# Masks, b_s rows and rope rows made on the chip, and early stores held back, in a hybrid gMLP and attention decoder step on eight cores

### Which function is being tuned?

```python
h = rms_norm(x, g_mix)
z = h @ w_in                          # u | v | q | k | v | gate_A | gate_B
q, k = rotary(q, pos), rotary(k, pos) # x1*cos - x2*sin, x2*cos + x1*sin
y_a = gelu(u) * (tril(w_s) @ layer_norm(gelu(v)) + b_s)   # chunks of 128, 8 heads
s = where(diff >= 0 and diff <= 128 and (block > 0 or j >= T), q @ k.T / 8, -inf)
y_b = sink_softmax(s) @ v
x = x + (sigmoid(ga) * (y_a @ w_pa) + sigmoid(gb) * (y_b @ w_pb)) @ w_o
z = rms_norm(x, g_ffn) @ w_up         # (1024, 6144)
c = conv_b + causal depthwise conv(z, width 3)
x = x + (gelu(c[:, :3072]) * c[:, 3072:]) @ w_down
y = rms_norm(x, g_final)              # also returned: last keys, values, gMLP and conv rows
```

### What was edited?

The rope table comes as 32 rows of cos and sin; ScalarE makes the other 96 rows and the signs. The mask `band` is no longer loaded: GpSimd makes it from zeros with two `affine_select` and an addition of a loaded column, `seen`. b_s comes as one row and is broadcast over the partitions by GpSimd. The rows of `lnv` and b_s are issued from ScalarE's queue. SyncE waits until the last weight chunk has landed before it issues the stores that stood behind its load.

```diff
--- before.py
+++ after.py
@@ -70,12 +70,12 @@
-N_ATT = 2 * P + 2 * HEADS + P + P + 1
-N_GM = HEADS * P + 4 * T
+N_ATT = 2 + 2 * HEADS + P + P + 1
+BSN = 4 * T
 N_CONV = NPAIR * 2 * 4 + NPAIR * 2 * 2
-def build(nc, x_own, x_prev, w_first, w_all, cols, rope, lnv, att_rows, gm_rows, att_ex, ws_ex, conv_rows,
+def build(nc, x_own, x_prev, w_first, w_all, cols, rope, lnv, bs_row, att_rows, gm_rows, att_ex, ws_ex, conv_rows,
           y, k_prompt, v_prompt, gm_prompt, gm_sample, k_sample, v_sample, v_new, conv_new):
     def sb(name, shape, dt=F32):
@@ -100,10 +100,11 @@
     Vt = sb("Vt", [P, TK])
     V2, VE = sb("V2", [P, 2, P]), sb("VE", [EX, P])
     attsb, attE = sb("attsb", [P, N_ATT]), sb("attE", [ER, T + P + 2])
-    band = attsb[:, 0:2 * P]
-    snk = attsb[:, 2 * P:2 * P + 2 * HEADS].rearrange("p (a h) -> p a h", a=2)
-    Vc = attsb[:, 2 * P + 2 * HEADS:3 * P + 2 * HEADS]
-    Kc = attsb[:, 3 * P + 2 * HEADS:N_ATT]
+    band = sb("band", [P, 2 * P])
+    seen = attsb[:, 0:2]
+    snk = attsb[:, 2:2 + 2 * HEADS].rearrange("p (a h) -> p a h", a=2)
+    Vc = attsb[:, 2 + 2 * HEADS:2 + P + 2 * HEADS]
+    Kc = attsb[:, 2 + P + 2 * HEADS:N_ATT]
     bandE, snE = attE[:, 0:T + P], attE[:, T + P:T + P + 2]
     Qz, Pe = sb("Qz", [P, EX, HEADS]), sb("Pe", [ER, T + P])
     PTe, PTx = sb("PTe", [P, 2, ER]), sb("PTx", [EX, ER])
@@ -146,10 +147,12 @@
     PT = at("PT", [P, KVH, 2, GRP * P], R_A + size(16, P))
     R_B = R_A + size(32, P)
     lnvb = at("lnvb", [P, 2, GMW], R_B)
-    gmsb = at("gmsb", [P, N_GM], R_B + size(2, GMW))
-    ws = gmsb[:, 0:HEADS * P].rearrange("p (h t) -> p h t", h=HEADS)
-    bs = gmsb[:, HEADS * P:N_GM].rearrange("p (a t) -> p a t", a=4)
+    ws = at("ws", [P, HEADS, P], R_B + size(2, GMW))
     R_C = R_B + size(2, GMW) + size(HEADS, P)
+    bs = at("bs", [P, 4, T], R_C)
+    bsrow = at("bsrow", [1, 2 * BSN], R_A + size(KT, TK))
+    assert R_A + size(KT, TK) + size(2 * BSN) <= R_B
     gvT, U, YA = (at(n, [P, 4, T], R_C + i * size(4, T)) for i, n in ((1, "gvT"), (2, "U"), (3, "YA")))
     MGh, MGl = (at(n, [P, KT, T], R_A + i * size(KT, T), F16) for i, n in enumerate(("MGh", "MGl")))
     G = at("G", [P, NPAIR, T], R_A)
@@ -176,6 +179,8 @@
     cols_in, rope_in, att_in, attE_in = sem("cols_in"), sem("rope_in"), sem("att_in"), sem("attE_in")
     lnv_in, gm_in, wsE_in, conv_in = sem("lnv_in"), sem("gm_in"), sem("wsE_in"), sem("conv_in")
     eye_one, eye_set, lnv_rdy = sem("eye_one"), sem("eye_set"), sem("lnv_rdy")
+    bs_in, bs_odd, bs_rdy, bd_zero, bd_rdy, rope_rdy = (
+        sem("bs_in"), sem("bs_odd"), sem("bs_rdy"), sem("bd_zero"), sem("bd_rdy"), sem("rope_rdy"))
     stored = sem("stored")
     w0_in = sem("w0_in")
@@ -265,20 +270,21 @@
         load_w(1)
         load_w(2)
         sp.dma_start(Xp[:, :, :], x_prev).then_inc(x_in[2], 16)
-        sp.dma_start(ropesb[:, :, :], rope).then_inc(rope_in, 16)
+        sp.dma_start(ropesb[0:32, :, :], rope).then_inc(rope_in, 16)
         load_w(3)
         sp.dma_start(attsb[:, :], att_rows).then_inc(att_in, 16)
         sp.dma_start(attE[:, :], att_ex).then_inc(attE_in, 16)
         load_w(4)
-        sp.dma_start(lnrow[:, :], lnv).then_inc(lnv_in, 16)
         for c in range(5, 11):
             load_w(c)
-        sp.dma_start(gmsb[:, :], gm_rows).then_inc(gm_in, 16)
+        sp.dma_start(ws[:, :, :], gm_rows).then_inc(gm_in, 16)
         sp.dma_start(wsE[:, :, :], ws_ex).then_inc(wsE_in, 16)
         load_w(11)
         sp.dma_start(convsb[:, :], conv_rows).then_inc(conv_in, 16)
         for c in range(12, CHUNKS):
             load_w(c)
+        sp.wait_ge(w_in[(CHUNKS - 1) % NW], 16 * ((CHUNKS - 1) // NW + 1))
         sp.wait_ge(k_rdy, 1)
         sp.dma_start(k_prompt, K[:, 0:P]).then_inc(stored, 16)
         sp.wait_ge(v_ev, 1)
@@ -329,6 +335,8 @@
             A(Hh[:, :, :], H[:, :, :], ACT.Copy, scale=X_UP).then_inc(h_hi, 1)
         act.dma_start(colsb[:, :, :], cols).then_inc(cols_in, 16)
+        act.dma_start(lnrow[:, :], lnv).then_inc(lnv_in, 16)
+        act.dma_start(bsrow[:, :], bs_row).then_inc(bs_in, 16)
         for i in range(2):
             act.wait_ge(x_in[i], 16)
@@ -336,6 +344,15 @@
         norm_root(1, slice(0, T))
         act.wait_ge(x_in[2], 16)
         A(sq1[:, :, T:TK], Xp[:, :, :], ACT.Square).then_inc(sq_done, 1)
+        act.wait_ge(rope_in, 16)
+        A(ropesb[32:64, :, :], ropesb[0:32, :, :], ACT.Copy)
+        A(ropesb[96:128, :, :], ropesb[0:32, :, :], ACT.Copy)
+        A(ropesb[64:96, 0, :], ropesb[0:32, 0, :], ACT.Copy)
+        A(ropesb[64:96, 1, :], ropesb[0:32, 1, :], ACT.Copy, scale=-1.0).then_inc(rope_rdy, 1)
+        act.wait_ge(rope_rdy, 1)
+        A(ropesb[0:32, 1, :], ropesb[0:32, 1, :], ACT.Copy, scale=-1.0).then_inc(rope_rdy, 1)
         norm_root(2, slice(T, TK))
@@ -387,6 +404,8 @@
         def probs(g):
             act.wait_ge(pt_done, g + 1)
+            if g == 0:
+                act.wait_ge(bs_rdy, 1)
             A(PT[:, g, :, :], PS[:, 1 + 2 * g:3 + 2 * g, :], ACT.Copy).then_inc(pt_rdy, 1)
         def attended():
@@ -474,7 +493,26 @@
         nc.gpsimd.affine_select(out=ident[:, :], in_=ident[:, :], compare_op=ALU.is_equal, fill=0.0, base=0,
                                 pattern=[[-1, P]], channel_multiplier=1).then_inc(eye_set, 1)
         pool.wait_ge(lnv_in, 16)
-        nc.gpsimd.partition_broadcast(lnvb[:, :, :].rearrange("p a c -> p (a c)"), lnrow[:, :]).then_inc(lnv_rdy, 1)
+        nc.gpsimd.partition_broadcast(lnvb[:, :, :].rearrange("p a c -> p (a c)"), lnrow[:, :])\
+            .then_inc(lnv_rdy, 1)
+        pool.wait_ge(bs_in, 16)
+        nc.gpsimd.partition_broadcast(bs[:, :, :].rearrange("p a t -> p (a t)"), bsrow[:, BSN:])\
+            .then_inc(bs_odd, 1)
+        nc.gpsimd.memset(band[:, :], 0.0).then_inc(bd_zero, 1)
+        pool.wait_ge(bs_odd, 1)
+        nc.gpsimd.partition_broadcast(bs[0:HD, :, :].rearrange("p a t -> p (a t)"),
+                                      bsrow[:, 0:BSN], channels=HD).then_inc(bs_rdy, 1)
+        pool.wait_ge(bd_zero, 1)
+        nc.gpsimd.affine_select(out=band[:, 0:P], in_=band[:, 0:P], compare_op=ALU.is_ge, fill=MASKED, base=0,
+                                pattern=[[-1, P]], channel_multiplier=1).then_inc(bd_rdy, 1)
+        pool.wait_ge(att_in, 16)
+        nc.gpsimd.tensor_scalar(band[:, P:2 * P], band[:, P:2 * P], 1.0, seen[:, 1:2], ALU.mult, ALU.add)\
+            .then_inc(bd_zero, 1)
+        pool.wait_ge(bd_zero, 2)
+        nc.gpsimd.affine_select(out=band[:, P:2 * P], in_=band[:, P:2 * P], compare_op=ALU.is_ge, fill=MASKED, base=0,
+                                pattern=[[1, P]], channel_multiplier=-1).then_inc(bd_rdy, 1)
         pool.wait_ge(gm_in, 16)
         nc.gpsimd.affine_select(out=ws[:, :, :], in_=ws[:, :, :], compare_op=ALU.is_ge, fill=0.0, base=0,
                                 pattern=[[0, HEADS], [1, P]], channel_multiplier=-1).then_inc(tri_done, 1)
@@ -561,7 +599,7 @@
         norm_rstd(2, slice(T, TK))
-        dve.wait_ge(rope_in, 16)
+        dve.wait_ge(rope_rdy, 2)
         link(TT(ropesb[:, :, :], ropesb[:, :, :], rstd[:, :].unsqueeze(1).broadcast_to([P, 2, TK]), ALU.mult))
         cos, sin = (ropesb[:, i:i + 1, 0:T].broadcast_to([P, GRP, T]) for i in range(2))
         dve.wait_ge(q_swap, 1)
@@ -592,6 +630,7 @@
         dve.wait_ge(attE_in, 16)
+        dve.wait_ge(bd_rdy, 2)
         link(TS(snk[:, 0, :], snk[:, 0, :], -1.0, None, ALU.mult))
         link(TS(snE[:, 0:1], snE[:, 0:1], -1.0, None, ALU.mult))
         for g in range(KVH):
@@ -656,7 +695,7 @@
         split_lo(GATE_LO_SPLITS[4])
-        dve.wait_ge(gm_in, 16)
+        dve.wait_ge(bs_rdy, 1)
         dve.wait_ge(mix_done, 1)
         TT(YA[:, :, 0:P], PS[:, 3, :].rearrange("p (a t) -> p a t", a=4), bs[:, :, 0:P], ALU.add)
         TT(YA[:, :, P:T], PS[:, 5, 0:4 * EX].rearrange("p (a t) -> p a t", a=4), bs[:, :, P:T], ALU.add)\
@@ -1060,14 +1099,13 @@
     half = HD // 2
     inv = (10000.0 ** (-np.arange(half) / half)).astype(f)
-    i = np.arange(P)
     w_s, b_s, sinks = a["w_s"][0], a["b_s"][0], a["sinks"][0]
     ws_ex = np.zeros((EX, HEADS, EX), f)
     for s in range(HALO):
         for t in range(s, HALO):
             ws_ex[s, :, t] = w_s[:, t, s]
     ws_ex[HALO, :, HALO] = w_s[:, 0, 0]
-    bs = np.concatenate([b_s, b_s[:, 0:HALO], b_s[:, 0:1]], axis=1)
+    bs = np.concatenate([b_s, b_s[:, 0:HALO], b_s[:, 0:1]], axis=1).reshape(4, 2, T).transpose(1, 0, 2)
     mask_ex = np.full((EX, HEADS, T + P), MASKED, f)
     for e in range(HALO):
         mask_ex[e, :, e:P + e + 1] = 0
@@ -1077,10 +1115,8 @@
     xp = a["x_prompt"][0]
     shared = {
         "w_first": w_all[0].reshape(P, 2, CH // 2).transpose(1, 0, 2), "w_all": w_all[1:], "cols": cols,
-        "lnv": np.concatenate([a["ln_v_g"][0], a["ln_v_b"][0]])[None],
-        "gm_rows": np.concatenate([
-            w_s.transpose(2, 0, 1).reshape(P, HEADS * P),
```

(14 more changed lines are left out.)

### Where does the old version spend its time?

One profiled execution on the slowest core, in us unless ns is written; L12 is line 12 of the kernel. 1 busy time (PEld: TensorE's weight loads), 2 busy tenths in 40 slices (PEclk: granted clock), 3 DMA queues, 4 the chain that ended last, 5 costly groups with the idle time before them and its releaser, 6 DMA issues.

```text
span 223.2 us, 6309 instructions; the slowest of 8 cores (218.8 to 223.2 us)
## 1 busy us (share of the span) xinstructions
PE 205.9 (92%) x2688; PEld 199.4 (89%) x2688; DVE 187.1 (84%) x357; ACT 154.9 (69%) x248; POOL 29.8 (13%) x56
## 2 busy tenths in 40 slices
PE   7679999998897999999999999998999997999970
PEld 7579898998597899999999999998999996999960
DVE  2436899899997978897899969999988999898754
ACT  3301696999676557526598689999987995887540
POOL 1000200022000000000012411515444121000000
PEclk9999999999999999999999999999999999999997
DMA  6999999999999999999999999999999999996002
GB/s 156 280 308 317 332 351 313 333 323 350 286 345 329 335 336 330 322 304 283 320 333 301 330 327 345 338 326 324 342 329 329 330 317 341 316 338 216 8 0 96
DMA packets 11021, 66.07 MB, mean 296 GB/s; under 512 B 1365, under 2 KB 2158, under 8 KB 3568
## 3 DMA queue, kind: packets, MB, share of 16 engines
q1 hardware_dynamic: 10848, 65.65, 90.1%
q10 hardware_dynamic: 144, 0.01, 0.0%
HBM read 64.44 MB, written 1.21 MB: 294 GB/s over the span
## 4 chain that ended last, share of the span: by engine, by line
PE 43%; DVE 24%; DMA 23%; issue 5%; ACT 2%; SPq 1%; DVEq 0%; ACTq 0%
PE PS L800 17%; DMA W<-in_every 16%; DVE Wl L504 11%; PE PS L805 8%; PE PS L807 8%; PE PS L806 8%; DMA Xp<-in_every 7%; DVE cc L744 3%; PE PS L869 1%; ACT Wh L316 1%; DVE ssum L559 1%; DVE Gl L755 1%; DVE H L555 1%; ACT cc L437 1%; DVE G L750 1%
## 5 line engine op out<-in xcount | busy, mean ns | idle before, releaser
L504 DVE SCALAR_TENSOR_TENSOR Wl<-W,Wh 128x2048 f16<-128x2048 f32 x40 | 91.1, 2284 | 4.5 <-ACT Wh L316 4.5
L316 ACT ACTIVATE Wh<-W 128x2048 f16<-128x2048 f32 x40 | 75.7, 1904 | 16.4 <-DMA W<-in_every 16.3
L800 PE MATMUL PS<-H,W 128*128 128x131 f32 (+1 forms) x608 | 72.4, 276 | 3.4 <-DMA W<-in_every 3.0
L800 PEld LDWEIGHTS PS<-H,W 128*128 128x128 f32 x608 | 69.8, 189 | 4.3 <-DMA W<-in_every 3.8
L805 PE MATMUL PS<-Hh,Wh 128*128 128x131 f16 x336 | 59.9, 223 | 2.9 <-ACT sig L385 1.8
L807 PE MATMUL PS<-Hh,Wl 128*128 128x131 f16 x336 | 59.9, 221 | 0.0
L806 PE MATMUL PS<-Hl,Wh 128*128 128x131 f16 x336 | 59.9, 220 | 0.0
L805 PEld LDWEIGHTS PS<-Hh,Wh 128*128 128x128 f16 x336 | 32.6, 97 | 4.9 <-issue 2.5
L805 PE MATMUL PS<-Gh,Wh 128*128 128x131 f16 x192 | 34.0, 223 | 1.2 <-DVE Gl L755 1.2
L806 PE MATMUL PS<-Gl,Wh 128*128 128x131 f16 x192 | 34.0, 220 | 0.0
L807 PE MATMUL PS<-Gh,Wl 128*128 128x131 f16 x192 | 34.0, 221 | 0.0
(11 more groups left out here) (198 smaller groups left out, 273.6 us busy)
## 6 DMA issues: line engine op xcount, KB each, us to landing
W<-in_every SPq DMA_DIRECT2D x58, 1024.0 KB, 14.3
W<-in_every SPq DMA_DIRECT2D x2, 512.0 KB, 6.5
gmsb<-in_every SPq DMA_DIRECT2D x1, 774.0 KB, 19.0
X<-in_every SPq DMA_DIRECT2D x2, 262.0 KB, 4.4
out_y<-X SPq DMA_DIRECT2D x2, 262.0 KB
Xp<-in_every SPq DMA_DIRECT2D x1, 512.0 KB, 14.9
attsb<-in_every SPq DMA_DIRECT2D x1, 264.5 KB, 17.7
ropesb<-in_every SPq DMA_DIRECT2D x1, 259.0 KB, 15.1
```

What stands on the lines that cost most here:

```text
L316: A(Wh[:, s % NH, :], W[:, c % NW, :], ACT.Copy, scale=W_UP).then_inc(hi_done, 1)
L504: STT(Wl[:, s % NH, :], W[:, SPLIT[s] % NW, :], W_UP, Wh[:, s % NH, :], ALU.mult, ALU.subtract)\
L800: return MM(out, W[:, c % NW, blk(i)], x, start=first, stop=last)
```

### How long did it take before?

| | |
|---|---|
| median of 3 runs | 224.76 us (223.52 to 245.62) |
| profiled execution, its own time | 224.96 us |
| its span, slowest core | 223.2 us (all cores 218.8 to 223.2) |
| PE, DVE, ACT, POOL busy | 92%, 84%, 69%, 13% |
| moved | 66.07 MB, mean 296 GB/s |
| `gmsb` (w_s and b_s), `attsb`, `ropesb` loads | 774.0, 264.5, 259.0 KB |
| stores of k, v, cached k, cached v | 64.0 KB each |
| stores of gm rows and conv rows | 256.0 and 144.0 KB |
| `lnvb` partition broadcast on POOL | 1.53 us |
| VectorE reads `band` first | 35.23 us |

### Did it help?

The edit saved 0.67% of the run time.

| | before | changed |
|---|---|---|
| median | 224.77 us | 222.89 us |
| ratio | | 0.9933, 95% interval 0.9914 to 0.9952 |
| beside each other again, with the experiments below | 222.32 us | 221.31 us, ratio 0.9962 (0.9941 to 0.9983) |

The kernel is faster by 0.7%, in the second comparison by 0.4%; predicted were 222.6 us and a range of 220.2 to 224.8. In some executions the cores of one die or of both had a granted clock near 0.86 and the kernel took some 242 to 246 us: the medians above count these in, the ratios leave them out (without them the medians are 224.25 and 222.89 us, and 222.25 and 221.30 us in the second comparison), and of the profiled execution of the changed kernel, in which cores 0, 1, 6 and 7 were such (239.1 to 241.0 us), only cores 2 to 5 (clock 0.977 to 0.994) are read. The other cores are read from the profile of the second comparison.

A forecast was written before the change was run, and what follows sets the result against it. The prediction saw the kernel between two limits, unpausing memory traffic and a nearly full TensorE. From 224.1 us it took 1.5 us, with 1.2 us for table bytes and 0.3 us for stores, giving 222.6 us, range 220.2 to 224.8.

The forecast's parts named there:

- the 0.59 MB of tables: Ahead of the weights: mask, rope and b_s bytes taken out let later chunks come 1.8 us sooner at 330 GB/s.
- 1.2 of the 1.8 us of traffic: From the saved table bytes, 1.2 us was counted to reach the end; TensorE, already full, gives the rest back.
- forecast sum of 1.5 us: Whole kernel: the total gain predicted, 224.1 us less 1.5, giving 222.6 us.
- holding back 0.67 MB of stores: Near the last weight chunks: 2.0 us of traffic moved, counted as 0.3 us because the last chunks are already early enough.
- no idle time in 160 to 180 us: In that window PE is busy for 20.00 of 20 us, so earlier weights find no TensorE idle time to fill.
- the chunk load of 17.16 us: On the chain of waits behind the gating table; its presence was why part of the 1.8 us should reach the end.
- The added work: Five ScalarE copies, some 2.3 us, before the second root, and GpSimd broadcasts and mask, about 6 us: none to 0.3 us.

### Why was the prediction right, and where its reasons were not?

**The main cause.** The gain is the 0.59 MB of tables that are no longer loaded: the weight chunks behind them land sooner, and TensorE and the engines that split the chunks wait less in the gating stage. Without these bytes weight chunk 15, read in the gating stage, landed at 62.3 to 62.6 us (mean of the eight cores, three variants of the changed kernel); in the kernel before with nothing but the stores held back it landed at 64.47 us. The prediction had 1.8 us for this, the bytes at 330 GB/s; measured are 1.9 to 2.1 us. From the first layer norm statistic to the first output of w_o that same kernel needs 48.02 to 48.98 us, by core, and the changed kernel 47.78 to 48.04 us. On core 4 PE was busy for 18.18 us of the 20 us from 60 to 80 us before and for 20.00 us after, at the same 335 GB/s. Put back at their old places, with all the on-chip work kept, the bytes took the gain away: 223.93 against 222.00 us (both against 222.54 us for the kernel before).

**What a byte costs was not measured cleanly.** The bytes put back cost 1.9 us, the bytes loaded late in the w_up stage 1.8 us by the ratios (1.0043 against 0.9962), and 0.59 MB at 330 GB/s is 1.8 us. That these agree is in part luck. In both cases some of the bytes were loads of their own, and such loads held the chunks up for longer than their bytes do: 0.27 MB of them cost 0.8 us more than the same bytes as a part of a table's load (6.78 against 5.97 us from the landing of chunk 10 to that of chunk 11, in the mean of eight cores of one execution each), and the late ones held up the next chunk by 3.0 us.

**The gain is cut off by a floor.** The prediction let 1.2 of the 1.8 us of traffic reach the end, since TensorE is full and gives the rest back. Measured is a net gain of 1.5 us by the ratio of the first comparison (0.9933), but only 0.8 us by that of the second (0.9962), and 0.6 us without the held stores (0.9971). So a part is given back, as predicted, and by the later comparisons more of it; that the first one meets the forecast sum of 1.5 us so closely is luck, the more so as 0.3 us of that sum were the stores. The reason is seen in the trace: cores that already stood near 48.0 us in the gating stage don't get clearly below it (47.73 us is the lowest of any). When TensorE no longer waits, the weight buffers come free hardly sooner, and the stream pauses: in the changed kernel chunk 15 landed 2.1 us earlier than with the stores alone held back, but the load of chunk 31 was issued only 0.5 us earlier. Windows of core 2 in 88 to 98 us, first with the stores alone held back and all tables loaded, then of the changed kernel (second comparison):

```profile
core 2: us, PE busy (x) PEld busy (x) DVE busy (x) ACT busy (x) POOL busy (x), PEclk, DMA share, GB/s
88.00:98.00 10.00, 9.75 (x140) 9.55 (x139) 9.13 (x18) 3.06 (x8) 0.00 (x0) 1.00 0.97 338
```

```profile
core 2: us, PE busy (x) PEld busy (x) DVE busy (x) ACT busy (x) POOL busy (x), PEclk, DMA share, GB/s
88.00:98.00 10.00, 9.76 (x140) 9.55 (x139) 9.04 (x18) 1.88 (x5) 0.00 (x0) 1.00 0.81 276
```

In the mean of the eight cores the DMA share falls there from 0.94 to 0.87 and the traffic from 325 to 292 GB/s. The lead of the chunks is lost again with it: against the kernel with only the stores held back it is 1.9 to 2.1 us at chunk 15, 0.7 to 0.8 us at chunk 31 and 0.2 to 0.6 us at chunk 55, near the end of w_up.

**The step that failed: the stores.** The prediction counted 0.3 us for holding back 0.67 MB of stores. With that edit alone the kernel took 221.99 us against 222.32, a ratio of 0.9992 (0.9963 to 1.0020), and, where the granted clock is 0.98 or more, the stretch from the end of w_up to the last statistic is 26.35 or 26.36 us in every kernel, with the stores early or late. TensorE works through the down projection without a gap and the last chunks are early either way. The prediction had argued so itself, and the right number by that argument was zero. The ratio can't exclude 0.3 us; the stretch, the same to 0.01 us, can.

**The reason that was too simple.** The prediction held that TensorE has no idle time in 160 to 180 us, so that there is nothing to lose there. That treated a full TensorE as one with slack in its supply, and one window as the whole stage. The trace of before shows it, on the core that was read (core 4, the chain that ended last, then a window):

```profile
131.65 9.86 DMA W<-in_every
...
160.56 9.76 DMA W<-in_every
```

```profile
core 4: us, PE busy (x) PEld busy (x) DVE busy (x) ACT busy (x) POOL busy (x), PEclk, DMA share, GB/s
140.00:160.00 20.00, 19.29 (x269) 18.98 (x267) 19.77 (x49) 18.52 (x39) 9.31 (x14) 1.00 1.00 335
```

Behind the load of 17.16 us at 65.42 us, these two chunk loads stand on the chain, in the w_up stage, and TensorE is idle for 0.71 us in 140 to 160 us. Accordingly, loading the same 0.59 MB at chunk 30 cost about as much as loading it early: on one core PE fell from 20.00 to 18.74 us in 140 to 160 us. Stream and TensorE are near balance there too, and a load added there is felt. For the forecast it made no difference, since the change took its bytes out early.

**A load that was read wrongly.** The prediction put the chunk load of 17.16 us on the chain behind the gating table. On that core the table was issued at 29.6 us and landed at 48.5 us; this load was issued only at 65.42 us, and five chunks that had been issued before it landed in the meantime, the last of them at 79.06 us. The table's bytes act by making every later chunk land later, and not in this load alone.

**The added work.** The prediction priced it at none to 0.3 us. ScalarE's copies ended at 21.74 us, ahead of a root at 23.87 us that waits for VectorE; the mask was ready long before its use. Core 0 of the changed kernel, second comparison (GpSimd's last part of the mask, VectorE's first reading of it):

```profile
L514 POOL TENSOR_SCALAR_AFFINE_SELECT band<-band x1: 292/292/292, 29.6 to 29.6; 128x128 f32<-128x128 f32 x1
```

```profile
L640 DVE CUSTOM_DVE_ANT_0 Pm<-PS,band x8: 418/421/425, 35.3 to 38.2; 128x256 f32<-128x256 f32 x8
```

It ends at 29.9 us and is read at 35.3 us. Nothing of the added work is on the path in these stages.

**What stays open.** With the bytes put back the kernel is 0.6% slower than the kernel before (1.0041 to 1.0078), 1.4 us that the sum of the parts doesn't hold. Beside the kernel with only the stores held back, the gating stage carries it: 49.33 us against 48.44 us, with 1.25 us of TensorE idle in 60 to 80 us on core 0 where that one has 0.57. The two kernels read the same bytes, but not in the same transfers: the b_s columns are a load of their own there, and the packets are 11167 to 11021. Chunk 15 lands 1.2 us later (65.67 against 64.47 us), and by the landings of chunks 10 and 11 0.8 us of that arise at this load. Why a load of its own costs more, and whether something else of the change takes time back, wasn't separated. Each figure of a stage or a landing is of one profiled execution, and two executions of the same work differed by 0.76 us in the gating stage.

### What carries over to other kernels?

When a stream of loads is never idle and the engine that eats it is nearly so, a small table ahead of the weights delays every chunk behind it by about its bytes divided by the stream's rate (1.9 to 2.1 us here for 0.59 MB, 1.8 us by the division). Making it on an idle engine is worth at most that, and less where the eater reaches its own time: 0.6 to 1.5 us here. Read the gain per stage and per core: a stage that comes out the same on all cores (48.0 us here) is near its floor, and I would expect nothing from further bytes taken out ahead of it, which no run tested. Compare stages between profiles of the same comparison, since the same work can differ by more than the gain between two of them. Putting bytes back to price them is only clean if they go in the same transfers. Moving stores off the stream is only worth something if the last loads are waited for; the stretch behind the last input shows it before any run.

### What did the runs show of the hardware?

**The change is worth less at a lower clock.** When the granted clock was near 0.85 on all cores the kernel before took 244.43 us, and the four edits lay between 0.9987 and 1.0009 of it, the late bytes included, which at full clock cost 0.8% against the changed kernel. The largest gain was 0.13%, with the bytes left out and the stores as before (0.9978 to 0.9997); the whole change was not timed at that clock. TensorE is then the limit, and behind the gating stage the stream waits. Core 5 with the stores alone held back, at that clock:

```profile
core 5: us, PE busy (x) PEld busy (x) DVE busy (x) ACT busy (x) POOL busy (x), PEclk, DMA share, GB/s
60.00:80.00 20.00, 19.60 (x302) 18.64 (x299) 19.06 (x21) 14.59 (x15) 0.00 (x0) 0.90 1.00 338
80.00:100.00 20.00, 19.94 (x261) 19.70 (x259) 16.42 (x24) 10.22 (x11) 0.00 (x0) 0.81 0.78 249
140.00:160.00 20.00, 20.00 (x245) 19.95 (x244) 16.20 (x40) 15.42 (x35) 4.22 (x12) 0.81 0.97 290
```

With the granted clock at 0.81 the traffic is 249 to 290 GB/s in stages where core 4 of the kernel before moves 322 and 335 GB/s at full clock, and TensorE is busy for 19.94 and 20.00 of the 20 us.

**Cores of even and odd number differ.** Beside two variants of the change, without the held stores and with the bytes put back, the kernel before took 220.1 to 220.3 us on cores 0, 2, 4 and 6 and 218.3 to 218.8 us on cores 1, 3, 5 and 7 (means of its runs); with the bytes left out and the stores as before all eight took 218.8 to 219.7 us. The slow half of each pair gained and the other half lost a little. In the second comparison (means over the executions that its ratio counts) the even cores went from 219.4 to 219.7 us to 218.5 to 218.8 us, and the odd ones from 218.4 to 218.8 us to 218.2 to 218.5 us: the even cores gained again, and the odd ones lost nothing. The Trainium skill, HBM Reference, Specifications (TRN2), says that the two cores of a pair share one HBM domain, at about 358 GB/s for each; the 335 GB/s of a core at a DMA share of 1.00 lies near it. That the change evens out a sharing of the pair is not shown by any run.

**GpSimd slows some of VectorE's instructions.** The broadcasts now fall beside the first norm. Core 5 of the changed kernel, second comparison, VectorE (GpSimd's broadcasts run from 14.93 to 17.92 us on this core):

```profile
13.81 0.98 DVE L551 RECIPROCAL tmp<-var 128x131 f32<-128x131 f32 x1
14.82 0.30 DVE L553 TENSOR_TENSOR tmp<-tmp,root 128x131 f32<-128x131 f32 x1
15.15 1.14 DVE L554 SCALAR_TENSOR_TENSOR root<-root,tmp 128x131 f32<-128x131 f32 x1
16.32 0.65 DVE L555 SCALAR_TENSOR_TENSOR rstd<-root,tmp 128x131 f32<-128x131 f32 x1
```

The last two took 0.29 us each with the broadcast at 26.6 us, in the kernel with only the stores held back, and 0.29 or 0.30 us on all eight cores of it. In the changed kernel one of them or both were longer on the six cores where they ran beside the broadcasts, and neither on cores 2 and 6, where they had ended, or nearly so, when the first began. The Trainium skill, GPSIMD Engine Reference, Specifications, names the cause: GpSimd shares its SBUF interface with VectorE, and instructions with two SBUF inputs contend for it. The trace agrees, 1.14 and 0.65 us for 0.29 us in instructions that read two SBUF tensors. It costs nothing here, since `rstd` isn't used before the landing of `Xp` at 18 us.
